# Two moves in a hybrid decoder trunk: retention's weights ahead of the mixed row's scale, and the mLSTM maxima's transfers requested by ScalarE

**Profile.** How to read it: one execution, slowest core, us unless ns; L and a number is a source line. 1 busy time by engine, 2 the same in 40 slices (tenths; PEclk the granted TensorE clock), 3 DMA queues, 4 the chain that set the end, 5 groups by cost and what they waited for, 6 DMA issues and landing times.

```text
span 1972.7 us, 38192 instructions
## 1 busy us (share of the span) xinstructions
PE 1896.0 (96%) x13790; PEld 1042.7 (53%) x13790; DVE 1655.3 (84%) x3999; ACT 887.6 (45%) x2342; POOL 319.3 (16%) x288
## 2 busy tenths in 40 slices
PE   6899999999999998999999999999999999999998
PEld 3555555555555555444455555555555555544443
DVE  7888888898988988765578888888988988888776
ACT  7844445444444446331266444444445444562100
POOL 3021111121111211030010111111211111111100
PEclk9999999999999999999999999999999999999999
DMA  9222222223222235896632223222232222448752
GB/s 338 65 47 68 57 56 56 56 67 71 56 56 56 56 69 141 174 278 166 197 137 62 62 67 68 56 56 56 56 68 61 66 57 56 113 132 189 165 150 97
DMA packets 321096, 192.50 MB, mean 98 GB/s; under 512 B 269000, under 2 KB 294665, under 8 KB 320845
## 3 DMA queue, kind: packets, MB, share of 16 engines
q1 hardware_dynamic: 305012, 159.69, 33.1%
q0 software_dynamic: 7424, 29.43, 4.2%
q10 hardware_dynamic: 8568, 2.18, 0.5%
HBM read 93.50 MB, written 41.13 MB: 68 GB/s over the span
## 4 chain that ended last, share of the span: by engine, by line
issue 36%; DVE 28%; PE 18%; POOL 9%; ACT 4%; DMA 4%; SPq 0%; POOLq 0%; DVEq 0%; ACTq 0%
PE J L1364 13%; POOL ST L2490 3%; DMA ST<-ST 2%; POOL ge L2485 2%; PE J L589 2%; DVE small L1978 2%; POOL ST L2481 2%; ACT W L573 1%; DVE sc_xr L1933 1%; DVE ST L1988 1%; DVE W L1932 1%; DVE small L1937 1%; POOL ge L2502 1%; DVE PB L2135 1%; DVE ge L1890 1%
## 5 line engine op out<-in xcount | busy, mean ns | idle before, releaser
L589 PE MATMUL J<-W,uT_mix 128*128 128x512 f16 (+2 forms) x3072 | 608.4, 355 | 6.6 <-DVE W L580 3.9
L589 PE MATMUL J<-W,x_mix 128*128 128x512 f16 (+2 forms) x3072 | 606.2, 354 | 7.5 <-DVE ST L1958 3.1
L589 PEld LDWEIGHTS J<-W,uT_mix 128*128 128x128 f16 x3072 | 292.6, 98 | 278.8 <-issue 13.0
L589 PEld LDWEIGHTS J<-W,x_mix 128*128 128x128 f16 x3072 | 293.7, 98 | 276.5 <-issue 13.3
L1483 ACT ACTIVATE PB<-J,out_scale 128x512 f32<-128x512 f32 (+2 forms) x224 | 131.5, 587 | 146.3 <-PE J L589 138.6
L1453 ACT ACTIVATE ST<-ST,small 128x1024 f16<-128x1024 f32 x32 | 36.7, 1148 | 188.0 <-DVE small L1984 188.0
L1364 PE MATMUL J<-W,EM_qkR_mix 128*128 128x512 f16 x480 | 115.3, 379 | 0.0
L2481 POOL TENSOR_TENSOR ST<-HH,ge 128x512 f32<-128x512 f32 x32 | 41.4, 1293 | 403.7 <-DVE HH L1921 403.7
L2490 POOL TENSOR_TENSOR ST<-ST,ge 128x512 f32<-128x512 f32 x32 | 67.8, 2118 | 222.7 <-DVE ST L1968 222.7
L1447 ACT ACTIVATE sc_xr<-sc_xr,small 128x128 f32<-128x128 f32 x256 | 98.5, 386 | 0.0
L1364 PE MATMUL J<-W,x_mix 128*128 128x512 f16 x400 | 97.9, 384 | 0.0
(11 more groups left out here) (481 smaller groups left out, 3433.6 us busy)
## 6 DMA issues: line engine op xcount, KB each, us to landing
W<-in_w_in POOLq DMA_DIRECT2D x8, 2048.0 KB, 10.1
mix_d<-ST SPq DMA_DIRECT2D x32, 512.0 KB, 2.6
sc_xr<-in_x_prompt SPq DMA_DIRECT2D x20, 512.0 KB, 5.2
sc_xr<-x SPq DMA_DIRECT2D x20, 512.0 KB, 5.2
ST<-in_w_in POOLq DMA_DIRECT2D x4, 2048.0 KB, 11.9
EM_qkR_mix<-maxima_d SPq DMA_DIRECT2D x64, 128.0 KB
W<-in_w_out SPq DMA_DIRECT2D x4, 2048.0 KB, 7.9
PB<-in_x_prompt SPq DMA_DIRECT2D x6, 512.0 KB, 4.3
```

The costliest lines, as they stand in the source:

```text
L589: mm = nc.tensor.matmul(out, stationary(k, a), moving[:, k, b, :], start=(k == 0 and n == 0), stop=(k == KT - 1 and n == 2))
```

**Old kernel.**

| what | value |
|---|---|
| device time, median of 3 | 1968.96 us (1968.64 to 1976.76) |
| profiled execution, its time | 1974.52 us |
| its span | 1972.7 us |
| PE (TensorE) busy | 1896.0 us, 96% |
| DVE (VectorE) busy | 1655.3 us, 84% |
| ACT (ScalarE) busy | 887.6 us, 45% |
| POOL (GpSimd) busy | 319.3 us, 16% |
| granted TensorE clock | 0.992 |

**Task.**

```python
def hybrid_layer(x, ...):
    u = rms_norm(x, norm_gain)
    proj = jnp.einsum('btd,dc->btc', u, w_in)          # 1024 -> 3592 columns
    ...
    # (A) mLSTM, chunk of 128 tokens
    m_t = jnp.maximum(g, jnp.max(d_log, axis=-1))      # row maxima
    w_intra = jnp.exp(d_log - m_t[..., None]) * jnp.einsum('bhtd,bhsd->bhts', qc, kc)
    ...
    # (B) retention, chunk of 128 tokens
    scores = jnp.einsum('bhtd,bhsd->bhts', qc, kc) * d_mat    # retention's weights
    o = (jnp.einsum('bhts,bhse->bhte', scores, vc)
         + inter[..., None] * jnp.einsum('bhtd,bhde->bhte', qc, S))
    ...
    # (C) sliding-window attention
    o = jnp.einsum('bnhgqk,bnkhd->bnqhgd', p / denom[..., None], vb)
    ...
    mix = jnp.concatenate([out_m, out_r, out_a], axis=-1)     # each times silu(gate)
    x = x + jnp.einsum('btc,cd->btd', mix, w_out)
```

**Change tried.** In the chunks that have a successor, VectorE runs `r_weights` ahead of `mix_size` instead of behind it. The store of the row maxima and the two broadcast loads leave SyncE's order and are requested by ScalarE in `rows_exp`: the store ahead of the four row operations, the loads behind them and behind a wait for the store.

```diff
-        def spread_maxima(sp, n):
-
-            sp.wait_ge(E["rows_scan"], keep(sp, n + 1))
-            sp.dma_start(maxima_d[:, :], rM).then_inc(E["m_spread"], 16)
-            sp.wait_ge(E["m_spread"], keep(sp, 48 * n + 16))
-            for o in range(2):
-                sp.dma_start(EM[:, 2 * o:2 * o + 2, :], maxima_d.rearrange("(i o) t -> o i t", o=2)[o].partition_broadcast(P)
-                             ).then_inc(E["m_spread"], 16)
-
...
             for p in range(NBLK):
                 keep_sample(p)
-                if p == (2 if layer else 3):
-                    spread_maxima(sp, N0)
...
                 if more:
-                    spread_maxima(sp, n)
                     next_x(n, c, "p_ready", n)
                     turn_probs(sp)
...
-                    spread_maxima(sp, n)
                     sp.wait_ge(E["p_ready"], n)
                     turn_probs(sp)
...
             def rows_exp(n):
                 act.wait_ge(E["cleared"], 2)
                 act.wait_ge(E["rows_scan"], n + 1)
+                act.dma_start(maxima_d[:, :], rM).then_inc(E["m_spread"], 16)
                 af(rE2, rM, ACT.Exp, bias=mprev, scale=-1.0)
                 af(rE3, rmt, ACT.Exp, scale=-1.0)
                 cp(cA, rA)
                 af(rE4, rA, ACT.Exp, bias=nML).then_inc(E["rows_exp"], 1)
+                act.wait_ge(E["m_spread"], keep(act, 48 * n + 16))
+                for o in range(2):
+                    act.dma_start(EM[:, 2 * o:2 * o + 2, :],
+                                  maxima_d.rearrange("(i o) t -> o i t", o=2)[o].partition_broadcast(P)
+                                  ).then_inc(E["m_spread"], 16)
...
                 if more:
                     q_lo(n, NBLK * n + 7)
+                    r_weights(n)
                     mix_size(n, keep(dve, c - 1))
-                    r_weights(n)
                     v_diff(n, odd)
                 gate_inverse(n, "r")
```

**Forecast.** The prediction took VectorE with its waits for ScalarE and the transpose to set each chunk; 1969 + 20 for the swap + 0 to 2 for the requests gave about 1989 us. It forecast 1988 us, 8 times in 10 between 1970 and 2002.

**Outcome.** New time over old: 1.011, so slower.

The changed kernel takes 1996.51 us (median of 4 runs, 1992.13 to 2001.45) against 1971.69 us for the kernel before (median of 4, 1968.64 to 1976.76): ratio 1.011, 95% interval 1.0083 to 1.0137. It is about 22 us slower by the ratio, 25 by the medians.

What follows compares the result with a forecast made beforehand.

Steps and rivals of the forecast that it cites:

- the base: Time of the kernel before from which the forecast summed: 1969 us.
- the cost of the requests: Maxima's store and loads moved to ScalarE: gain and loss cancel within 0.1 to 0.3 us a chunk, -3 to +6 us.
- Who sets the chunk: Middle 30 chunks: VectorE with its waits for ScalarE and the transpose sets a chunk; TensorE waits, about 0.6 us a chunk.
- The swap's cost: VectorE's wait at the gate inverse grows from 0.34 to about 1.02 us, the scale coming 0.68 us later: 20 us.
- The transpose's wait: VectorE's 1.2 us a chunk waiting for the probabilities' transpose mostly goes, up to 1.1 us a chunk.
- The hold of ScalarE: Requests between row exponentials and mLSTM gate exponential hold ScalarE 0.9 to 1.2 us with the store, delaying VectorE as much.
- The other side: Requests hold ScalarE only some 0.3 us, VectorE keeps 0.9 a chunk: -7, 1962 us; chance of over 0.5% faster 0.12.

**Why the prediction was right.**

The forecast was 1988 us (1970 to 2002), slower; the changed kernel takes 1996.5 us, 1.1% slower. The mechanism was right; of the 8.5 us between the two, 2.7 lie in the base (1969 us against a median of 1971.7) and most of the rest in the cost of the requests, which was put too low. The main cause is the swap, retention's weights ahead of the mixed row's scale on VectorE: with it alone the kernel took 1993.4 us against 1972.7, because VectorE's wait for ScalarE at retention's gate inverse grew from 0.34 to 0.94 us in each chunk, in a loop whose length VectorE sets.

**Who sets the chunk.** The prediction said that TensorE, 96% busy, is the one that waits, and that VectorE, 84% busy, with its waits sets the length of a chunk, since no row shows VectorE waiting for TensorE. That held. Taking VectorE's 0.34 us wait at the gate inverse away from the kernel before, by running ScalarE's exponential ahead of its pass over the mixed row's high part, without touching anything TensorE waits for directly, made it 0.33% faster (1967.1 us against 1972.7). And removing TensorE's stops for the weights by the swap (8.7 us in 14 stops) brought nothing: TensorE ran ahead to the attention scores, where it waited 14.4 us in 12 stops for VectorE to have read retention's result. The Trainium skill, "Perfetto Trace Analysis", section "Optimization Strategy", has one find the gaps on the engine that is being optimized and the instruction whose semaphore ends each. The traces agree in that both kinds of TensorE's gaps here, 8.7 us for the weights and then 14.4 us at the scores, end with an instruction of VectorE; it is VectorE's own gaps that had to be counted.

**The swap's cost.** The prediction said that the scale comes 0.68 us later, so that ScalarE's 1.15 us high part and the exponential behind it do too, and that VectorE's wait at the gate inverse grows from 0.34 to about 1.02 us: 20 us in 30 chunks. The wait measured 0.94 us, so the step is 0.60 us and not 0.68: VectorE starts its next operation 0.60 us after the weights, while their row is 0.68 us long. That makes 18 us in 30; the chunk grew by 0.54 to 0.58 us, which makes 17 us in 30, and the ratio of the swap alone (1.0088) makes 17 us too, though its medians are 20.7 us apart. With the swap kept and the exponential run ahead of the high part, the kernel took 1977.4 us; with the values' change ahead of it as well, 1965.7 us, below the 1971.1 us of the kernel before. So the swap costs time only through what stands behind the high part in ScalarE's order. Nor does it gain any: the kernel before with only the exponential moved is as much faster (0.33% against 0.25%). The kernel before with both operations moved was not run; with the exponential alone moved its list of waits has none left for the values' change.

**The requests.** The prediction said that VectorE's 1.2 us wait for the probabilities' transpose mostly goes, and that requesting the maxima's store and two loads from ScalarE delays ScalarE so that the two cancel, for 0 to 2 us in the sum within a span of -3 to +6. (Its 0.1 to 0.3 us a chunk is 3 to 9 us in 30 chunks, which does not give that span.) With the requests alone moved the kernel took 1978.7 us against 1972.7, 6 us more. The transpose's wait went as said, from 15.7 to 1.0 us in the stretch of 13 chunks. The rest was mis-sized in two terms. The hold of ScalarE is 0.3 us for the store and 0.47 us for the loads, less than the 0.9 to 1.2 us assumed; yet together with the later mLSTM gate inverse it did eat the whole gain in the second layer (38.3 us of waits against 38.4). What was left out is the landing of the maxima: in the first layer VectorE waited 7.5 us in 9 chunks for them, up to 2.1 us once. The kernel before has no such wait there. By these profiles it is the term that puts the request side at +6 and not at +1: the chunk grew by 0.44 us in the first layer and not at all in the second. Of where requests go, the Trainium skill, "DMA: Bandwidth & Descriptors", section "Issuing engines are not separate DMA queues", says that those of different engines end on the same 16 DMA engines and interleave. The traces do not contradict it, but no run isolates it. They show that the loads were requested as soon after the row maxima as before (1.54 against 1.48 us after the maxima's last operation starts) and landed later: VectorE, arriving 0.75 us later than before, still had to wait for them. What changed around them is that the 512 KB of x and the transpose are now requested about 1.05 us earlier, with the first load and ahead of the second. That company, or the other engine's queue, may be the reason; neither was tried, nor why it costs 7.5 us in one layer and 2.7 in the other.

**The other side.** The way to a faster kernel, 1962 us, needed the requests to hold ScalarE some 0.3 us in all. The store alone takes that, and the loads 0.47 us more, before any wait for their landing.

**Left open.** With the whole change and the exponential run first, single runs spread from 1979.8 to 1998.0 us (median 1989.2), where the swap and the requests measured apart lead to about 1985 us (0.34% and 0.30% over 1972.7). The only profile of it is of its fastest run; what the slower ones wait for is not known.

**What to carry to other kernels.**

An engine that is 84% busy can set the loop while one at 96% follows: look for the engine that never waits for the other, add up its waits, and ask of each reordering what it does to them. Moving an operation ahead of another on the limiting engine moves the other back by the time between their starts, here 0.60 us for a row of 0.68 us. Before that is done, follow what the delayed result releases on the next engine, and whether something the limiting engine needs soon stands behind it there. Here the swap cost 0.88%, and nothing once ScalarE's short, urgent operations (0.40 us the first) were put ahead of its long one (1.15 us) that nobody was waiting for yet. It never paid: the gain came from ScalarE's order, and the kernel without the swap had it too (0.33%).

**What the runs showed of the hardware that was not expected.**

The two loads requested by ScalarE cost it less than the length of their rows: the requests are 0.41 and 0.49 us long, and the gap in ScalarE's work is 0.47 us, because they overlap an exponential that stands ahead of them in the order. The store's request, with nothing to overlap, costs 0.3 us for a row of 0.27.

A load can land later without being requested later. With the requests alone moved, the maxima's loads were requested 0.06 to 0.1 us later than before, counted from the row maxima, and VectorE, which had never waited for them in the first layer, waited in 9 of 12 chunks, 0.8 us on average (7.5 us in 9), although it came for them 0.75 us later. Two transfers of SyncE, 512 KB of x and the transpose, are now requested with them and no longer behind them; that these are the cause is not shown.
